# Four modulation units of layer one and two of layer two leave the mixer and stand behind its output matrices and the router's logits

## The chip, the core and the metric

The kernel runs on one core of a Trainium2 chip. The core has five engines that run side by side and meet only at semaphores: TensorE (PE, matrix products), VectorE (DVE), ScalarE (ACT), GpSimd (POOL) and SyncE (SP), which here issues nearly all DMAs. The metric is the device time of one execution in microseconds (us). The kernel before takes 1405.37 us, the median of 3 runs (1404.73 to 1405.46).

## The reference, cut to what matters

Two layers run over 256 tokens of 1024 channels. A conditioning vector `c` gives six modulation vectors per layer; each layer has a token mixer, a norm, a mixture of experts and a second norm.

```python
c_act = jax.nn.silu(c)
for l in range(DEPTH):
    mod = jnp.einsum('bd,dn->bn', c_act, w_ada[l]) + b_ada[l]          # (1, 6144)
    shift1, scale1, gate1, shift2, scale2, gate2 = jnp.split(mod[:, None, :], 6, axis=-1)
    u = x * (1.0 + scale1) + shift1
    h = token_mixer(u, ...)      # w_in (1024 x 7168), three branches, three gates, w_o
    x = layer_norm(ALPHA * x + gate1 * h, ln1_g[l], ln1_b[l])
    u = x * (1.0 + scale2) + shift2
    h = grouped_moe(u, ...)      # router: top 1 group of 4, top 2 of its 4 experts; 16 experts
    x = layer_norm(ALPHA * x + gate2 * h, ln2_g[l], ln2_b[l])
```

`w_ada[l]` is 1024 x 6144. What counts here is when each of its parts is needed: `shift1` and `scale1` of layer two not before layer one is over, `gate2` not before the end of the experts of its own layer.

## The kernel before, in words

All weights come from HBM in units of 1024 x 512 float32 (2 MB). The ring in SBUF has six slots. In the mixer slots 0 to 3 hold raw units; slots 4 and 5 hold `w_hi`, the rounded high half of a unit, written by ACT (L617), and POOL writes the low half `w_lo` over the raw unit (L478). In the expert stage all six slots hold raw expert weights, three (w1, w3, w2) for each of two experts.

`MIXER_UNITS` (L87) is the order in which SP loads the units, `MIXER_ORDER` (L95) the order in which PE uses them. A unit `("in"|"gate"|"branch"|"o", n)` is a product with the 256 tokens: 96 matmuls at L1346, or L1343 where the tokens stand still; each high and low half counts, so it is three matmuls for every tile. A unit `("ada", n)` is one twelfth of the modulation: its `("sum", n)` is 8 matmuls in four 32-column quarters of the array (`partial_sums`, L1319), the copy of the result to `ada_sum` is made by DVE (`ada_unit`, L783), and its `("ada", n)` is a few matmuls that fold the partitions (L1305 for the gate rows 4, 5, 10, 11; L1309 or L1312 for the others), after which DVE stores the part (`ada_out`). Units 0 to 3 in the mixer of layer one are shift1 and scale1 of layer two; units 10 and 11 are gate2 of the layer itself. Products, sums and folds take turns in six banks of PSUM (0 to 5); banks 6 and 7 belong to the convolution, which DVE runs in the mixer (`conv31`, L832). Before PE fills a bank it waits until the use six turns earlier was drained (`open_bank`, L1287).

After `("o", 0)` and `("o", 1)` DVE adds the residual (L884, L885, L887), ACT takes the root (`deviation`, L601), DVE normalises (L871), PE transposes (`turn2`, L1359), computes the router's logits (L1457, L1464), DVE does the routing up to the mask (L1148), PE ranks the tokens (L1471 to L1475), sets the four banks in which the experts' sums are gathered to zero (L1482), and gathers the sorted tokens by a product with one-hot rows (L1490), once DVE has made those (L1173, L1176). Then the experts run (L1527 first). Beside this POOL subtracts for `x_lo` (L530), writes zeros into four tiles (L531 to L534), and DVE makes the experts' inputs. I call the stretch from the end of `o` to the first expert the gap; there is one in each layer.

SP issues its DMAs in program order. Behind the mixer's units it issues the six weights of experts 0 and 1, each as soon as the last use of its slot is over (`mixer_left`, L435), then waits for the experts' block counts.

## Time and profile before

| | |
|---|---|
| median of 3 runs | 1405.37 us |
| the profiled execution | 1403.9 us, its span 1402.1 us |
| PE busy, PE weight load busy | 1248.3 us (89%), 984.2 us (70%) |
| DVE, ACT, POOL busy | 644.4, 435.5, 590.0 us |
| chain of waits that ended last | PE 70%, DMA 13%, DVE 9%, ACT 3% of the span |
| granted clock of PE, mean | 0.946 |
| HBM read | 382.03 MB |
| mixer of layer one | 43 to 414 us |
| gap, then experts of layer one | 414 to 462 us, 462 to 725 us |
| mixer of layer two | 738 to 1093 us |
| gap, then experts of layer two | 1093 to 1137 us, 1137 to 1389 us |

The profile is of one execution. A row of the chain of waits says at which time which instructions held up what came after; a row of a timeline says when they ran, and in square brackets how long the engine had been idle and what ended that. A granted clock of 1.00 is 2.4 GHz on TensorE, 0.50 is 1.2 GHz.

### The profile page before, as it was taken

Reading aid. Unit: us, or ns where it says so; the run is one execution under the profiler, and the core shown is the slowest. Engines: PE = TensorE matmul, PEld = TensorE weight load, DVE = VectorE, ACT = ScalarE, POOL = GpSimd, SP = SyncE. Lnnn points to the kernel's source line nnn. Section 1 sums busy time; section 2 is a strip of 40 time slices with the busy share of each in tenths; the row PEclk is TensorE's granted clock in tenths of the full one; section 3 lists DMA queues with packets and bytes.
Section 4 is the critical chain, followed back from the end, with each engine's and each line's share of the span. In section 5 each row is a group of like instructions: output and inputs, shape, how many; then the busy total and the mean of one; then the engine's idle time right before and its main releaser. Section 6 shows DMA issues by size and latency. Waiting matters only on the chain.

```text
span 1402.1 us, 22844 instructions
## 1 busy us (share of the span) xinstructions
PE 1248.3 (89%) x9024; PEld 984.2 (70%) x9025; DVE 644.4 (46%) x1270; ACT 435.5 (31%) x571; POOL 590.0 (42%) x273
## 2 busy tenths in 40 slices
PE   6799999999986788889979999999999589798884
PEld 2788999999974455555538989999998455455552
DVE  0275887351245332222352858773156642323225
ACT  0344433445512111112134442444562111212111
POOL 0697976676832100000035978677886120000000
PEclk7799999999996899999989999999999699999997
DMA  9876575657753699998937567656365639979990
GB/s 350 327 282 238 203 271 209 240 181 271 284 201 127 239 422 422 422 421 338 389 124 263 206 214 280 246 182 240 130 223 199 240 156 424 422 293 427 419 403 30
DMA packets 113828, 384.06 MB, mean 274 GB/s; under 512 B 4640, under 2 KB 4896, under 8 KB 104544
## 3 DMA queue, kind: packets, MB, share of 16 engines
q1 hardware_dynamic: 111776, 371.82, 69.4%
q0 software_dynamic: 1984, 11.27, 2.1%
q8 instruction: 50, 0.82, 0.3%
q14 instruction: 18, 0.15, 0.0%
HBM read 382.03 MB, written 1.05 MB: 273 GB/s over the span
## 4 chain that ended last, share of the span: by engine, by line
PE 70%; DMA 13%; DVE 9%; ACT 3%; issue 2%; SPq 2%; POOL 1%; DVEq 0%; ACTq 0%
PE bank L1346 33%; PE bank L1527 14%; DMA ring<-in_w 10%; PE bank L1550 7%; PE bank L1343 6%; PE bank L1507 3%; PE bank L1319 2%; DVE x_tok L896 2%; DMA ring<-in_w_in 1%; PE bank L1490 1%; PE bank L1422 1%; ACT w_hi L617 1%; DMA ring<-in_w_gate 1%; PE bank L1482 1%; DVE bank L832 1%
## 5 line engine op out<-in xcount | busy, mean ns | idle before, releaser
L478 POOL TENSOR_TENSOR w_lo<-ring,w_hi 128x1024 fp32r<-128x1024 f32 x224 | 545.6, 2477 | 450.9 <-ACT w_hi L617 445.9
L617 ACT ACTIVATE w_hi<-ring 128x1024 fp32r<-128x1024 f32 x224 | 224.8, 1052 | 396.4 <-DMA ring<-in_w_in 191.9
L1346 PE MATMUL bank<-u_hi,w_hi 128*128 128x256 f32 x1152 | 332.5, 289 | 14.3 <-DVE u_lo L913 11.4
L1346 PE MATMUL bank<-u_lo,w_hi 128*128 128x256 f32 x1152 | 327.5, 284 | 0.0
L1346 PE MATMUL bank<-u_hi,w_lo 128*128 128x256 f32 x1152 | 327.4, 284 | 0.0
L1527 PE MATMUL bank<-ring,shared 128*64 128x256 f32 x2240 | 262.9, 395 | 51.4 <-issue 34.6
L1527 PEld LDWEIGHTS bank<-ring,shared 128*64 128x64 f32 x2240 | 181.9, 143 | 143.6 <-issue 65.0
L1346 PEld LDWEIGHTS bank<-u_hi,w_hi 128*128 128x128 f32 x1152 | 222.7, 193 | 25.2 <-DVE u_lo L913 9.0
L1346 PEld LDWEIGHTS bank<-u_lo,w_hi 128*128 128x128 f32 x1152 | 222.8, 193 | 1.1 <-issue 1.0
L1346 PEld LDWEIGHTS bank<-u_hi,w_lo 128*128 128x128 f32 x1152 | 222.7, 193 | 0.0
L832 DVE SCALAR_TENSOR_TENSOR bank<-shared,chan_sb,bank 128x256 f32<-128x256 f32 x464 | 184.0, 480 | 0.4 <-DVE shared L1021 0.2
L1550 PE MATMUL bank<-ring,shared 128*64 128x512 f32 x560 | 127.9, 598 | 8.9 <-ACT shared L726 8.9
L1243 DVE TENSOR_TENSOR shared<-bank,shared 128x256 f32<-128x256 f32 x35 | 14.9, 425 | 172.7 <-PE bank L1527 172.7
L1550 PEld LDWEIGHTS bank<-ring,shared 128*64 128x64 f32 x560 | 37.1, 136 | 77.2 <-issue 60.0
L730 ACT ACTIVATE shared<-bank 64x512 f32<-64x512 f32 x70 | 41.4, 591 | 131.8 <-PE bank L1550 131.4
L1346 PE MATMUL bank<-y_hi,w_hi 128*128 128x256 f32 x256 | 72.8, 284 | 0.0
L1346 PE MATMUL bank<-y_hi,w_lo 128*128 128x256 f32 x256 | 71.3, 279 | 0.0
L726 ACT ACTIVATE shared<-bank 128x256 f32<-128x256 f32 x35 | 13.4, 383 | 166.8 <-PE bank L1539 166.8
L1204 DVE TENSOR_SCALAR y_two_hi<-shared,slot_gate 128x1024 fp32r<-128x1024 f32 x37 | 27.9, 753 | 78.9 <-ACT shared L730 78.8
L1319 PE MATMUL bank<-ring,c_col 128*32 128x512 f32 x384 | 51.5, 662 | 10.5 <-DMA ring<-in_w_ada 10.5
L723 ACT ACTIVATE shared<-bank 128x256 f32<-128x256 f32 x35 | 13.4, 383 | 127.8 <-PE bank L1527 127.8
L1346 PEld LDWEIGHTS bank<-y_hi,w_hi 128*128 128x128 f32 x256 | 48.1, 188 | 3.0 <-issue 3.0
(219 smaller groups left out, 1534.1 us busy)
## 6 DMA issues: line engine op xcount, KB each, us to landing
ring<-in_w SPq DMA_DIRECT2D x96, 2048.0 KB, 14.6
ring<-in_w_in SPq DMA_DIRECT2D x28, 2048.0 KB, 9.8
ring<-in_w_ada SPq DMA_DIRECT2D x24, 2048.0 KB, 8.8
ring<-in_w_gate SPq DMA_DIRECT2D x12, 2048.0 KB, 8.9
ring<-in_w_branch SPq DMA_DIRECT2D x12, 2048.0 KB, 8.0
ring<-in_w_o SPq DMA_DIRECT2D x4, 2048.0 KB, 8.8
shared<-in_rows POOLq DMA_DIRECT2D x3, 1024.0 KB, 5.1
row_buf<-in_rows POOLq DMA_DIRECT2D x3, 1024.0 KB, 7.3
```

Of the source, the lines that this page charges most:

```text
L478: nc.gpsimd.tensor_tensor(w_lo[:, u % RAW, chunk(c), :], w_raw(u)[:, chunk(c), :], w_hi[:, m % 2, chunk(c), :], ALU.subtract).then_inc(w_l ...
L617: nc.scalar.activation(w_hi[:, m % 2, chunk(c), :], w_raw(u)[:, chunk(c), :], ACT.Copy).then_inc(w_hi_ready, 1)
L730: ins = nc.scalar.activation(y_two[q * BLOCK:(q + 1) * BLOCK, h * HALF:(h + 1) * HALF], ps_y[h * BLOCK:(h + 1) * BLOCK, :], ACT.Copy)
L832: v.scalar_tensor_tensor(out=y_b[:, k, :] if j == CV_TAPS - 1 else acc, in0=cv_in[:, k, j:j + T], scalar=chan_at(l, CV_W + j, k), in1=acc, ...
L896: v.tensor_tensor(x_tok[:, t, :], x_tok[:, t, :], norm_in[:, row, :], op).then_inc(signal, 1)
L1204: v.tensor_scalar(y_parts[0][:], y_two, slot_gate[:, 0:1], None, ALU.mult).then_inc(y_split, 1)
L1319: ins = mm(ps[q * QUAD:(q + 1) * QUAD, :], c_col[:, k, :], w[:, k, :], start=(k < P // QUAD), stop=(k >= KD - P // QUAD), skip_group_check ...
L1343: ins = mm(banks[i][:], a[:, k, i * P:(i + 1) * P], w[:, k, :], **flags)
L1346: ins = mm(banks[i][:, j * T:(j + 1) * T], w[:, k, at_m * P:(at_m + 1) * P], a[:, k, :], **flags)
L1507: ins = mm(moe_sum[t][h][:], picked[:, t * P:(t + 1) * P], part[:, h * HALF:(h + 1) * HALF], start=False, stop=(last is not None and n == ...
L1527: ins = mm(ps[h * BLOCK:(h + 1) * BLOCK, 0:T], xe[:, k, :], w[:, k, h * T:(h + 1) * T], start=(k == 0), stop=(k == KD - 1))
L1550: ins = mm(ps_y[h * BLOCK:(h + 1) * BLOCK, :], turned[:, c * P + half * BLOCK:c * P + (half + 1) * BLOCK], w[:, f, h * HALF:(h + 1) * HALF ...
```

## The change

In layer one the units 2, 3, 10 and 11, in layer two the units 10 and 11 (there are no units 0 to 3 there) leave their places between the mixer's products.

- Units 2 and 3 (`BEHIND`) are the last of the mixer's list. SP loads them into raw slots behind the `o` units; PE makes both sums and both folds right behind `("o", 1)`, ahead of the wait for the norm. ACT copies the sums, one ahead of the root and one behind it; DVE stores them between the norm's rows and the turn.
- Units 10 and 11 (`LATE`) are loaded into slots 4 and 5 as soon as the `o` products no longer read `w_hi` there, ahead of the experts' weights. PE makes both sums behind the logits, in banks 6 and 7; ACT copies them behind the exponential; PE makes the folds behind the ranks, in the same banks; DVE stores them after it has made the positions, ahead of its part of the gathered tokens.
- PE's zero products come ahead of the ranks now, not behind them. POOL writes its four zeros as soon as `("o", 1)` is done, ahead of `x_lo`.
- The banks are handed out by `place_banks`: six in turn as before, fixed ones for the ranks (5), the late sums and folds (6, 7) and the gathered tokens (4 to 7). PE waits for the use before in the same bank.

PE in the mixer of layer one, around `mix` (L1411 before, L1437 now), and further on at the mean and the variance (L1422, L1448); of the 96 matmuls of each product one or two rows stand here. First before:

```order
L1346 MATMUL bank<-u_hi,w_lo 128x256
L1319 MATMUL bank<-ring,c_col 32x512 x8
L1411 MATMUL bank<-shared 128x128 x16
L1346 MATMUL bank<-u_hi,w_hi 128x256
...
L1305 MATMUL bank<-ada_sum,ones 128x512
...
L1319 MATMUL bank<-ring,c_col 32x512 x8
...
L1305 MATMUL bank<-ada_sum,ones 128x512
...
L1319 MATMUL bank<-ring,c_col 32x512 x8
L1422 MATMUL bank<-shared,mean_w 128x256 x8
```

And now:

```order
L1372 MATMUL bank<-u_hi,w_lo 128x256
L1437 MATMUL bank<-shared 128x128 x16
L1372 MATMUL bank<-u_hi,w_hi 128x256
...
L1345 MATMUL bank<-ring,c_col 32x512 x8
L1448 MATMUL bank<-shared,mean_w 128x256 x8
```

The sums and folds of units 10 and 11 are gone from here; the sum of unit 0 ahead of the mean has stayed.

PE in the gap of layer one, from the last product with `w_o` (`merged_hi`) to the first matmul of the gathered tokens (`onehot`), before:

```order
L1343 MATMUL bank<-w_lo,merged_hi 128x512
L1359 MATMUL bank<-ident,x_tok 128x128 x16
L1457 MATMUL bank<-u_ch,router_sb 32x256 x8
L1464 MATMUL bank<-quad_sum,shared 128x16 x2
L1471 MATMUL bank<-shared,prec 128x16
...
L1475 MATMUL bank<-shared,ones 128x16
L1482 MATMUL bank<-shared 128x512 x4
L1490 MATMUL bank<-onehot,x_hi 128x512
```

And now:

```order
L1369 MATMUL bank<-w_lo,merged_hi 128x512
L1345 MATMUL bank<-ring,c_col 32x512 x16
L1338 MATMUL bank<-ones,ada_sum 128x1 x8
L1385 MATMUL bank<-ident,x_tok 128x128 x16
L1483 MATMUL bank<-u_ch,router_sb 32x256 x8
L1490 MATMUL bank<-quad_sum,shared 128x16 x2
L1345 MATMUL bank<-ring,c_col 32x512 x16
L1505 MATMUL bank<-shared 128x512 x4
L1510 MATMUL bank<-shared,prec 128x16
...
L1331 MATMUL bank<-ada_sum,ones 128x512 x2
L1527 MATMUL bank<-onehot,x_hi 128x512
```

Two sums and two folds stand behind the output product, two sums and the zeros (L1505) between the logits and the ranks (L1510), two folds behind the ranks. In layer two the first two rows of additions are absent.

ACT in the gap of layer one, from the merged halves to the router's exponential, before:

```order
L700 ACTIVATE merged_hi<-bank 128x512 x2
L601 ACT_TABLE_LOAD
L601 ACTIVATE std<-aggr,eps 128x2
L572 ACTIVATE u_ch<-bank,mod 128x256 x4
L705 ACTIVATE x_hi<-x_tok 128x1024 x2
```

And now:

```order
L729 ACTIVATE merged_hi<-bank 128x512 x2
L631 ACTIVATE ada_sum<-bank 128x512
L624 ACT_TABLE_LOAD
L624 ACTIVATE std<-aggr,eps 128x2
L631 ACTIVATE ada_sum<-bank 128x512
L595 ACTIVATE u_ch<-bank,mod 128x256 x4
L736 ACTIVATE x_hi<-x_tok 128x1024 x2
```

The copy of the first sum stands ahead of the table load for the root, the second behind the root.

The diff, cut to its core (the tables are shown by one line each, the deleted calls of units 2, 3, 10 and 11 by two):

```diff
-               ("branch", (1, 0)), ("ada", 3), ("branch", (1, 1)), ("o", 0), ("o", 1)]
+               ("branch", (1, 0)), ("branch", (1, 1)), ("o", 0), ("o", 1), ("sum", 2), ("sum", 3), ("ada", 2), ("ada", 3)]
...
+BEHIND, LATE = (2, 3), (10, 11)
+LATE_SLOT = {10: 4, 11: 5}
...
-MIX = [[len(range(s, len(units), RAW)) if s < RAW else 0 for s in range(RING)] for units in UNITS]
+MIX = [[len(range(s, len(units), RAW)) if s < RAW else 1 for s in range(RING)] for units in UNITS]
...
-    uses += [(("partial", 0), "dve"), (("logits", 0), "dve"), (("ranks", 0), "dve")]
+    uses += [(("partial", 0), "dve"), (("logits", 0), "dve")]
+    uses += [(("sum", n), "act") for n in LATE] + [(("ranks", 0), "dve")] + [(("ada", n), "dve") for n in LATE]
...
+FIXED_BANK = {("ranks", 0): 5, ("sum", 10): 6, ("sum", 11): 7, ("ada", 10): 6, ("ada", 11): 7}
+FIXED_BANK.update({("gather", k): GATHER_BANK + k % GATHER_BANKS for k in range(KD)})
...
+def place_banks(uses):
+
+    bank_of, freed_by, last, turn = {}, {}, {}, FIRST_BANK
+    for what, _ in uses:
+        if what in FIXED_BANK:
+            b = FIXED_BANK[what]
+        else:
+            b, turn = turn % BANKS, turn + 1
+        bank_of[what], freed_by[what], last[b] = b, last.get(b), what
+    return bank_of, freed_by
...
-                        unit_read(sp, l, UNIT[l][PRODUCTS[s - RING]])
+                        filled(sp, l, ("sum", {slot_n: n for n, slot_n in LATE_SLOT.items()}[s]))
...
+                for n in LATE:
+                    s = LATE_SLOT[n]
+                    unit_read(sp, l, UNIT[l][PRODUCTS[s - RING]])
+                    alone(sp)
+                    sp.dma_start(slot(s), ada_v[l][:, :, n * HALF:(n + 1) * HALF]).then_inc(unit_in[s], 16)
...
+                filled(pool, l, ("o", 1, 1))
+                nc.gpsimd.memset(y_two, 0.0).then_inc(moe_zeroed, 1)
+                nc.gpsimd.memset(turned, 0.0).then_inc(moe_zeroed, 1)
+                nc.gpsimd.memset(sorted_ch[:, :, SLOTS:SORTED], 0.0).then_inc(moe_zeroed, 1)
+                nc.gpsimd.memset(pick, 0.0).then_inc(moe_zeroed, 1)
                 for t in range(TT):
                     pool.wait_ge(x_hi_ready, TT * l + t + 1)
                     nc.gpsimd.tensor_tensor(x_lo[:, t, :], x_tok[:, t, :], x_hi[:, t, :], ALU.subtract).then_inc(x_lo_ready, 1)
...
+            def copy_sum(l, n):
+
+                if ("sum", n) not in USE[l]:
+                    return
+                filled(act, l, ("sum", n))
+                nc.scalar.activation(ada_sum[:, n % 2, :], bank(l, ("sum", n))[:], ACT.Copy).then_inc(drained["act"], 1)
...
+                copy_sum(l, BEHIND[0])
                 deviation(l, 1)
+                copy_sum(l, BEHIND[1])
                 turn(l, "turn2", 0, SHIFT2, SCALE2)
...
                 nc.scalar.activation(r_small[:, 1], r_small[:, 0], ACT.Exp).then_inc(exp_ready, 1)
+                for n in LATE:
+                    copy_sum(l, n)
...
-                ada_unit(l, 10)
...
-                ada_out(l, 10)
...
                 norm_rows(l, 1, x_tok, None, None, None, ln1_done)
+                for n in BEHIND:
+                    ada_out(l, n)
                 turn(l, "turn2", SHIFT2, SCALE2)
...
                 v.tensor_scalar(small(POS), small(POS), -1.0, None, ALU.add).then_inc(pos_step, 1)
+                for n in LATE:
+                    ada_out(l, n)
+                after_drain(dve, l, ("ada", LATE[0]))
                 for k in range(1, KD, 2):
                     filled(dve, l, ("gather", k))
...
+                for n in LATE:
+                    s = LATE_SLOT[n]
+                    ps = open_bank(l, ("sum", n))
+                    pe.wait_ge(unit_in[s], 16 * (LOADS_BEFORE[l][s] + 1 + (s < NEXT)))
+                    partial_sums(slot(s), ps)
+
+                pe.wait_ge(moe_zeroed, 4 * (l + 1))
+                after_drain(pe, l, ("turn2", KD // 2 - 2))
+                after_drain(pe, l, ("logits", 0))
+                for t in range(TT):
+                    for h in range(2):
+                        mm(moe_sum[t][h][:], turned[:, 0:P], y_two[:, h * HALF:(h + 1) * HALF], start=True, stop=False, skip_group_check=True)
+
                 ps = open_bank(l, ("ranks", 0))
...
+                for n in LATE:
+                    ps = open_bank(l, ("ada", n))
+                    after_drain(pe, l, ("sum", n))
+                    ada(n, ps)
```

## Rows read from the trace of the kernel before

**Rows 1.** Page, part 5: busy us, mean ns of one, idle before it

```profile
L478 POOL TENSOR_TENSOR w_lo<-ring,w_hi 128x1024 fp32r<-128x1024 f32 x224 | 545.6, 2477 | 450.9 <-ACT w_hi L617 445.9
```

**Rows 2.** Chain of waits, mixer of layer one: start us, us, what

```profile
232.05 0.70 DVE ada_sum L783
...
244.58 0.86 PE bank L1305 x2
245.44 11.50 PE bank L1346 x96
256.94 1.85 PE bank L1319 x16
...
379.93 0.79 PE bank L1312 x8
```

**Rows 3.** Timeline of PE around the mix: start us, us, engine, what

```profile
226.44 1.93 PE L1319 MATMUL bank<-ring,c_col 128*32 128x512 f32 x16
228.29 4.01 PE L1411 MATMUL bank<-shared 128*128 128x128 f32 x32
232.84 0.35 PE L1346 MATMUL bank<-u_hi,w_hi 128*128 128x256 f32 x1 [0.53 <-DVE ada_sum L783]
```

**Rows 4.** Timeline of PE, gap of layer one

```profile
419.75 3.68 PE L1359 MATMUL bank<-ident,x_tok 128*128 128x128 f32 x16 [5.42 <-DVE x_tok L871]
...
427.13 1.00 PE L1464 MATMUL bank<-quad_sum,shared 128*128 128x16 f32 x4 [0.63 <-DVE shared L1109]
434.51 0.58 PE L1471 MATMUL bank<-shared,prec 128*128 128x16 f32 x2 [6.38 <-DVE shared L1148]
```

**Rows 5.** Chain of waits, gap of layer one

```profile
437.32 6.14 PE bank L1482 x8
443.47 7.84 PE bank L1490 x32
```

**Rows 6.** Chain of waits, gap of layer two

```profile
1106.28 1.02 PE bank L1464 x4
...
1113.66 0.58 PE bank L1471 x2
...
1116.47 6.19 PE bank L1482 x8
```

**Rows 7.** Timeline of ACT, gap of layer one

```profile
394.26 1.28 ACT L601 ACT_TABLE_LOAD   x1
417.63 0.29 ACT L601 ACTIVATE std<-aggr,eps 128x2 f32<-128x2 f32 x1 [22.09 <-DVE aggr L862]
```

**Rows 8.** Timeline of DVE, gap of layer one

```profile
428.61 0.80 DVE L1115 TENSOR_TENSOR shared<-shared 128x32 f32<-128x32 f32 x1
...
430.13 0.19 DVE L1119 TENSOR_TENSOR shared<-shared 128x32 f32<-128x32 f32 x1
...
440.11 1.41 DVE L1176 SCALAR_TENSOR_TENSOR onehot<-shared,onehot 128x512 fp32r<-128x512 f32 x2
```

**Rows 9.** Windows, PE alone: from:to, us, busy, granted clock, DMA share, GB/s

```profile
16.00:38.00 22.00, 18.08 (x80) 0.50 1.06 378
```

**Rows 10.** The same view, two windows of 1 us and one of 4

```profile
418.00:419.00 1.00, 0.00 (x0) 0.71 0.91 377
...
442.00:443.00 1.00, 1.00 (x4) 0.85 0.00 0
...
721.00:725.00 4.00, 4.00 (x35) 1.00 0.00 0
```

**Rows 11.** Timeline of PE at the start of the program

```profile
27.41 3.64 PE L1319 MATMUL bank<-ring,c_col 128*32 128x512 f32 x16
```

**Rows 12.** Timeline of POOL, gap of layer one

```profile
424.65 4.71 POOL L530 TENSOR_TENSOR x_lo<-x_tok,x_hi 128x1024 fp32r<-128x1024 f32 x2 [27.97 <-ACT x_hi L705]
429.31 0.52 POOL L531 MEMSET shared<- 128x512 f32 x1
```

**Rows 13.** Timeline of PE, first matmuls of the first expert

```profile
461.97 4.45 PE L1527 MATMUL bank<-ring,shared 128*64 128x256 f32 x20 [10.68 <-DVE shared L1220]
```

More of the change, by code:

```diff
@@ L96 @@
                ("sum", 6), ("in", 2), ("ada", 6), ("in", 4), ("sum", 7), ("in", 3), ("ada", 7), ("in", 5), ("sum", 8), ("in", 10),
-               ("ada", 8), ("in", 11), ("sum", 9), ("in", 0), ("ada", 9), ("in", 1), ("sum", 10), ("mix", 0), ("gate", (0, 0)),
-               ("ada", 10), ("gate", (0, 1)), ("sum", 11), ("branch", (0, 0)), ("ada", 11), ("branch", (0, 1)), ("sum", 0),
+               ("ada", 8), ("in", 11), ("sum", 9), ("in", 0), ("ada", 9), ("in", 1), ("mix", 0), ("gate", (0, 0)),
+               ("gate", (0, 1)), ("branch", (0, 0)), ("branch", (0, 1)), ("sum", 0),
                ("mean", 0), ("gate", (2, 0)), ("ada", 0), ("var", 0), ("gate", (2, 1)), ("sum", 1), ("branch", (2, 0)),
-               ("ada", 1), ("branch", (2, 1)), ("sum", 2), ("gate", (1, 0)), ("ada", 2), ("gate", (1, 1)), ("sum", 3),
-               ("branch", (1, 0)), ("ada", 3), ("branch", (1, 1)), ("o", 0), ("o", 1)]
+               ("ada", 1), ("branch", (2, 1)), ("gate", (1, 0)), ("gate", (1, 1)),
+               ("branch", (1, 0)), ("branch", (1, 1)), ("o", 0), ("o", 1), ("sum", 2), ("sum", 3), ("ada", 2), ("ada", 3)]
 assert PRODUCTS == [u for u in MIXER_ORDER if u in PRODUCTS]
@@ L133, in bank_uses @@
         elif what in ("mean", "sum", "ada"):
-            uses.append(((what, n), "dve"))
+            uses.append(((what, n), "act" if what == "sum" and n in BEHIND else "dve"))
         elif what == "var":
@@ L388, in bank @@
         def bank(l, what):
-            if what[0] == "gather":
-                return psum[GATHER_BANK + what[1] % GATHER_BANKS]
-            return psum[(USE[l][what] + FIRST_BANK) % BANKS]
+            return psum[BANK_OF[l][what]]
         block = ctx.enter_context(nc.Block())
@@ L625, in _ @@
                 for n in (4, 5) if l else ():
-                    filled(act, l, ("sum", n))
-                    nc.scalar.activation(ada_sum[:, n % 2, :], bank(l, ("sum", n))[:], ACT.Copy).then_inc(drained["act"], 1)
+                    copy_sum(l, n)
                 if l:
@@ L802, in ada_out @@
             def ada_out(l, n):
-                if ("ada", n) not in UNIT[l]:
+                if ("ada", n) not in USE[l]:
                     return
@@ L1475, in _ @@
                 fill(("ranks", 0), mm(ps[:, 2 * EXPERTS:3 * EXPERTS], ones[:], mask[:, 1], start=False, stop=True))
-                pe.wait_ge(moe_zeroed, 4 * (l + 1))
-                after_drain(pe, l, ("turn2", KD // 2 - 2))
-                after_drain(pe, l, ("ranks", 0))
-                for t in range(TT):
-                    for h in range(2):
-                        mm(moe_sum[t][h][:], turned[:, 0:P], y_two[:, h * HALF:(h + 1) * HALF], start=True, stop=False, skip_group_check=True)
+                for n in LATE:
+                    ps = open_bank(l, ("ada", n))
+                    after_drain(pe, l, ("sum", n))
+                    ada(n, ps)
                 for k in range(KD):
```

27 lines of the change are left out of this document (7 added, 20 removed).

## The prediction

> **What bounds the kernel now.** I read the chain of waits first. TensorE holds 70% of it, and in both mixers it is a string of products of some 11.5 us each with the sums and folds of the modulation between them [rows 2]. So what PE does between two products there is on the path. The timeline of PE around the mix showed the one exception: after the mix PE stood 0.53 us until DVE had copied a sum [rows 3]. Then I read the timelines of PE, DVE, ACT and POOL in the two gaps. There PE is mostly idle and slow: the output product ends at 414.33 (419.75 less 5.42), PE waits 5.42 us for the norm, does turn, router and logits until 428.13, waits 6.38 us for the mask, ranks, and then spends 6.14 us on the zero products [rows 4, 5]. The one-hot rows are ready at 441.52 (440.11 + 1.41) [rows 8], 1.95 us before the zeros end at 443.47; so the zeros, not the routing, release the gathering. Last I read the granted clock in windows: the mean of 0.71 from 418 to 419 puts its fall at 418.4, 4.1 us after the output product, and the 0.85 from 442 to 443 its rise at 442.3, 5.0 us after the zero products began [rows 10].
>
> **Part one, the mixers.** A sum costs PE 1.85 us, the fold of a gate row 0.86, that of a shift or scale 0.79 [rows 2].
> Layer one: units 2 and 3 give back 2 x (1.85 + 0.79) = 5.28 us. Unit 11 gives 1.85 + 0.86 = 2.71, the fold of unit 10 0.86. The sum of unit 10 does not give its 1.85: without it the mix starts at 226.5 and ends near 230.5, but the second half of the next product's banks is the one of the product before the mix, which DVE drains at 231.8, just ahead of the copy at 232.05 [rows 2, 3]. PE starts the next product at about 231.9 and not at 232.84, a gain of 0.93. Together 9.8 us.
> Layer two has units 10 and 11 alone, and the same 5.35 us between the end of the product and that drain: 0.93 + 0.86 + 2.71 = 4.5 us.
> The sum is -14.3 us. It could be less if PE then waited elsewhere, since each product now follows the one before with less time for ACT and POOL. A unit costs POOL four instructions of 2.48 us, 9.9 us against PE's 11.5 [rows 1, 2], so I leave the sum as it is and keep 4 us of doubt.
>
> **Part two, loads.** The expert weights no longer start early. Before, the first ones went out while the last products ran; now six of them stand behind the two late units, the second of which waits for the end of `o` at 414.3. At the 378 GB/s of the start [rows 9] a unit of 2.1 MB takes 5.6 us, so the second late unit is in by 420, expert 0 has its three by about 437 and expert 1 by about 454. Expert 0 starts at 461.97 and expert 1 only behind it [rows 13]: the loads are covered by 25 us. The late sums are wanted at 427, after their units. Cost 0. If the cover were gone each unit late would cost 5.6 us.
>
> **Part three, the norm of layer one.** ACT now copies sum 2 ahead of the root. The sum ends at 414.33 + 1.85 = 416.2, the copy takes 0.6 to 0.7 more (DVE's takes 0.70 [rows 2]), and the table load of 1.28, which ran at 394 and cost nothing, follows it: the root starts at 418.1 and not at 417.63 [rows 7]. That is +0.5 us for norm, turn and all behind. The sums themselves run from 414.35 to 418.05, in PE's idle 5.42 us. The second fold ends before the turn can start.
>
> POOL's zeros move beside the residual. In the trace a two-input operation of DVE waits while POOL subtracts (0.80 us at 428.61 beside `x_lo`), and the same kind of operation takes 0.19 at 430.13 beside the zeros [rows 8, 12]; I take no cost. The Trainium skill (GPSIMD Engine Reference, section 1, Specifications) says that the engine shares its SBUF interfaces with VectorE and contends with instructions of two SBUF inputs or in a two-port mode. By that rule the norm's scaling could be held by up to the length of the zeros, some 2 us (four writes, 0.52 for 512 columns), if they met; but they end near 416.7 and the scaling starts after 418, so the sum stays.
>
> **Part four, PE in front of the ranks.** This is where the change can cost. Behind the logits stand two sums and the zeros, and the ranks wait for all of them. A sum takes 1.85 at full clock and 3.64 at half [rows 2, 11]; the zeros take 6.14 when nearly all at half [rows 5] and four times 0.86, 3.45, at full. So the queue is 7.15 us long at full clock and 14.2 at half, against 6.38 us in which PE waited there. What decides is when the clock comes back. The nearest rows: it came back 5.0 us into the zeros, and sums at full clock held it (721 to 725, clock 1.00) [rows 10]; against that, at the start of the program it stayed at 0.50 for 22 us with PE 18.08 us busy, in sums of 3.64 with small folds between [rows 9, 11]. The stretch now is unbroken, so I take the rise at 4.6 us into it.
> Layer two: the sums start at 1107.3. Sum one ends at 1110.9, the clock rises at 1111.9, sum two ends at 1113.3, the zeros at 1116.7. The ranks start there and not at 1113.66 [rows 6], but at full clock they take 1.1 us less (an estimate: five matmuls, the first 0.58 at half clock, make some 2.3 together), and from their start to the one-hot rows it was 7.0 us (434.51 to 441.52), so now 5.9: gathering starts at 1122.6 against 1122.66. Nothing lost, nothing won.
> Layer one: sums 2 and 3 keep the clock up till about 422, so most of the turn that starts at 420.2 runs at full speed and the logits end at 427.0. With the same steps the zeros end at 436.4 and gathering starts at 442.3 against 443.47: -1.2 us with the 0.5 of the table load in it.
>
> **Part five, the gathering.** Before, it ran at full clock, 7.84 us, since the zeros ran right up to it [rows 5, 10]. Now PE has 1.1 us of ranks, 1.7 of folds and then 3 us idle ahead of it. It costs 0 if the clock holds and 2.5 us if it falls (5 us at half speed). I take 2.3, nearer to the fall, since the ranks are thin and the start of the program shows a fall at partly busy PE. DVE stores the two gate rows ahead of its gathered tokens; bank 6 is wanted after two of the eight parts, 2.0 us into the gathering; DVE has some 1.1 us of small operations left after the one-hot rows, then 0.70 for the row, so it is drained at 1.8, and bank 7 at 2.5 for 2.9. No wait.
> The Trainium skill (TensorE: Matmul & The Clock Gate, "HAM oscillation") has it that idle gaps between bursts send TensorE back to half clock and each burst then starts slow. The trace agrees with it at 418.4. By that rule taken strictly both gatherings start at half, as I have priced.
>
> **Sum.** Mixers -14.3; gap one -1.2 + 2.3 = +1.1; gap two 0 + 2.3 = +2.3; together -10.9. Against the profiled execution, 1403.9: 1393.0. The median of the runs lies 1.5 above that execution, so 1394.4 us.
>
> **Rivals.**
> A: sums in quarters of the array do not lift the clock; the zeros alone do. For it the start of the program, against it 721 to 725. Layer two: sums until 1114.6, zeros until 1120.5, gathering at 1126.4, +3.8 and +2.5; layer one +2.7 and +2.5. Together +11.5 - 14.3 = -2.8: 1402.6.
> B, the slower side: half clock through the whole gap, gathering included. Queue 14.2 us from 1107.3 or 428.6, ranks at half: gathering starts 5.8 us late in layer two and 6.4 in layer one, and takes 15.7 instead of 7.84. That is 27.8 in both: 1418.9. It decides from 7.15 us per gap on. For it the 22 us at 0.50; against it that the clock rose in a dense stretch of 5 us in both gaps.
> C: the clock holds through gap one and rises at once in gap two. Then the queue of gap one runs from 425.7 to 432.9 and the mask, held a little by `x_lo`, is the later at 433.7; gathering starts 5.9 us on, at 439.6 (-3.9). In gap two it is 1107.3 + 7.15 + 5.9 = 1120.3 (-2.4). With no cost in the gathering: -20.6, 1384.8.
> D: the mixer gives back 4 us less, because ACT or POOL becomes late between the closer products: 1398.4. For it that a unit's place in the stream shrinks from up to 14.2 us (11.50 + 1.85 + 0.86) to 11.5, with POOL at 9.9; against it that PE waited for neither engine with the places as they were.
>
> **Chances.** Forecast (1390 to 1399) 0.66, A 0.15, B 0.04, C 0.08, D 0.07. A measurement of this kernel can tell 0.2%, 2.8 us, from no change, so A stands on the edge, and I give it half to faster and half to the same. Faster 0.88, same 0.07, slower 0.05. The range that holds 8 in 10 is 1389 to 1403, from short of C up to A.
>
> **What would show it.** Right: in the mixers no L1305 pair or sum from the mix to the mean but that of unit 0, PE idle about 1.4 us after the mix, `o` ending 9.8 us earlier in layer one; two sums at full speed right behind `o`; the root about 0.5 us later after it; the clock at 1.00 before the zeros end; ranks starting 2 to 3 us after the mask in gap two; the first part of the gathering at half clock. Wrong: a wait for a DMA ahead of the late sums or of expert 0, zeros at half clock to their end (A, B), a mixer that has shrunk by clearly less than its sums (D), or DVE's scaling (L871) longer than before beside POOL.

## The result

The changed kernel takes 1386.72 us (median of 4 runs, 1383.52 to 1387.95) against 1405.05 (4 runs, 1402.85 to 1405.46) for the kernel before: ratio 0.9874, 95% interval 0.9860 to 0.9888, or 18 us faster. The forecast was 1394.4 with a range of 1389 to 1403. The direction was right; the size was wrong, and the time lies outside the range. The profiled execution is the fastest of the four: 1383.52, with a span of 1381.8.

First the page: its share of the chain and its row of granted clock (tenths of full speed in 40 equal slices).

```profile
PEclk8799999999998999999989999999999889999998
...
PE 72%; DMA 13%; DVE 7%; ACT 3%; issue 3%; POOL 1%; SPq 0%; DVEq 0%; ACTq 0%
```

The mean clock of the span is 0.963, against 0.946 before; over all runs measured here it was 0.956 to 0.967 in the changed kernel and 0.946 to 0.959 in the one before. That is a first hint, and no more, that the time did not come from the mixers alone. The chain of waits behind the mix of layer one (start us, us, what):

```profile
227.25 0.70 DVE bank L976
...
231.11 0.70 DVE ya_lo L983
...
231.84 0.70 DVE ya_lo L983
...
232.63 45.88 PE bank L1372 x384
278.50 1.85 PE bank L1345 x16
```

This answers to [rows 2] and [rows 3]. The copy of a sum is gone, PE now waits for DVE's drain, and four products run in one piece of 45.88 us.

The timeline of PE in gap one (start us, us, engine, line, operation, count, and in brackets its idle time before and what ended it), which answers to [rows 4] and [rows 5]:

```profile
404.29 3.64 PE L1345 MATMUL bank<-ring,c_col 128*32 128x512 f32 x32
...
410.31 2.06 PE L1385 MATMUL bank<-ident,x_tok 128*128 128x128 f32 x16 [0.17 <-DVE x_tok L904]
413.52 1.07 PE L1483 MATMUL bank<-u_ch,router_sb 128*32 128x256 f32 x16 [1.15 <-ACT u_ch L595]
...
415.74 3.64 PE L1345 MATMUL bank<-ring,c_col 128*32 128x512 f32 x32
419.31 3.70 PE L1505 MATMUL bank<-shared 128*128 128x512 f32 x8
423.03 0.37 PE L1510 MATMUL bank<-shared,prec 128*128 128x16 f32 x2
...
424.14 1.96 PE L1331 MATMUL bank<-ada_sum,ones 128*128 128x512 f32 x4
429.12 0.61 PE L1527 MATMUL bank<-onehot,x_hi 128*128 128x512 f32 x1 [3.02 <-issue]
```

Everything up to the folds runs at full speed: turn 2.06 us (3.68 before), router 1.07 (1.93 before), two sums 3.64, ranks at 0.37 a pair (0.58 before). The ranks start as the mask comes. Gap two of the same execution:

```profile
1081.45 3.67 PE L1385 MATMUL bank<-ident,x_tok 128*128 128x128 f32 x16 [5.45 <-DVE x_tok L904]
1086.26 1.07 PE L1483 MATMUL bank<-u_ch,router_sb 128*32 128x256 f32 x16 [1.14 <-ACT u_ch L595]
...
1088.48 3.64 PE L1345 MATMUL bank<-ring,c_col 128*32 128x512 f32 x32
1092.05 3.70 PE L1505 MATMUL bank<-shared 128*128 128x512 f32 x8
1096.30 0.36 PE L1510 MATMUL bank<-shared,prec 128*128 128x16 f32 x2 [0.55 <-DVE shared L1175]
...
1102.38 0.79 PE L1527 MATMUL bank<-onehot,x_hi 128*128 128x512 f32 x1 [3.01 <-issue]
```

Here the turn is slow, but the router behind it is already fast, so the clock came back before the late sums. Windows give the clock itself (us, busy time and count of PE, PEld, DVE, ACT, POOL, then the granted clock, DMA share, GB/s):

```profile
404.00:430.00 26.00, 20.80 (x143) 10.83 (x142) 19.37 (x64) 9.19 (x14) 6.92 (x6) 1.00 1.03 413
430.00:434.00 4.00, 4.00 (x12) 3.35 (x12) 2.12 (x4) 0.87 (x2) 0.00 (x0) 0.57 1.03 438
...
1079.00:1085.00 6.00, 3.55 (x16) 3.27 (x16) 2.98 (x7) 2.01 (x5) 0.00 (x0) 0.50 1.07 421
1085.00:1102.00 17.00, 12.06 (x75) 5.19 (x74) 12.64 (x43) 4.82 (x7) 4.79 (x2) 0.99 1.02 425
1102.00:1106.00 4.00, 3.62 (x9) 2.93 (x10) 2.42 (x10) 0.78 (x1) 0.00 (x0) 0.57 0.98 418
```

In gap one the clock stood at full until 430; before, it fell at 418.4 [rows 10]. In both gaps it fell during PE's 3 us of idle time behind the folds or within 1 us after it, and part of the gathering ran at 1.2 GHz.

### The profile page after: what moved, and what is told of

Read it like the earlier page. It is cut to its first block, busy times and chain, and to the rows that moved or that the text cites. A ratio compares the mean times of both kernels' runs of the same rounds, so it can differ in the third digit from the quotient of the medians.

```text
span 1381.8 us, 22852 instructions
## 1 busy us (share of the span) xinstructions
PE 1234.3 (89%) x9024; PEld 978.6 (71%) x9025; DVE 641.6 (46%) x1264; ACT 441.6 (32%) x577; POOL 592.7 (43%) x273
## 4 chain that ended last, share of the span: by engine, by line
PE 72%; DMA 13%; DVE 7%; ACT 3%; issue 3%; POOL 1%; SPq 0%; DVEq 0%; ACTq 0%
PE bank L1372 35%; PE bank L1564 14%; DMA ring<-in_w 11%; PE bank L1587 7%; PE bank L1369 6%; PE bank L1544 3%; PE bank L1345 2%; DVE x_tok L929 2%; PE bank L1527 1%; DMA ring<-in_w_in 1%; DMA ring<-in_w_ada 1%; PE bank L1448 1%; ACT shared L759 1%; POOL w_lo L501 1%; ACT w_hi L647 1%
## 5 line engine op out<-in xcount | busy, mean ns | idle before, releaser
L647 ACT ACTIVATE w_hi<-ring 128x1024 fp32r<-128x1024 f32 x224 | 227.8, 1054 | 380.4 <-DMA ring<-in_w_in 184.3
L1564 PE MATMUL bank<-ring,shared 128*64 128x256 f32 x2240 | 260.0, 392 | 51.9 <-issue 35.0
L1234 DVE TENSOR_SCALAR y_two_hi<-shared,slot_gate 128x1024 fp32r<-128x1024 f32 x37 | 27.9, 753 | 78.4 <-ACT shared L763 78.3
```

Of the source, the lines that this page charges most:

```text
L647: nc.scalar.activation(w_hi[:, m % 2, chunk(c), :], w_raw(u)[:, chunk(c), :], ACT.Copy).then_inc(w_hi_ready, 1)
L1234: v.tensor_scalar(y_parts[0][:], y_two, slot_gate[:, 0:1], None, ALU.mult).then_inc(y_split, 1)
L1564: ins = mm(ps[h * BLOCK:(h + 1) * BLOCK, 0:T], xe[:, k, :], w[:, k, h * T:(h + 1) * T], start=(k == 0), stop=(k == KD - 1))
```

## The experiments

Two theories. One: what moved the gaps is TensorE's clock. The sums behind `o` and behind the logits run in what was its idle time and keep the granted clock up or bring it back sooner, so turn, router, zeros and ranks take less. Two: the gaps got shorter by their order, since the zeros left the path between ranks and gathering.

One profiled execution of each kernel is not enough here, since the clock changes at other places in another execution. So the stages of all of them stand in one table, from the first to the last row of each stage in PE's timeline, in us. "Start" is from the end of the last output product to the first matmul of the gathering (in the kernel before, and where zeros or fillers run right up to it, that one is issued 0.4 to 0.6 us early, into their tail), "length" that of the gathering, "total" from the output product to the first expert.

| kernel | end of `o`, layer one | gap one: start, length, total | experts, layer one | mixer, layer two | gap two: start, length, total | span |
|---|---|---|---|---|---|---|
| before | 414.33 | 28.57, 8.39, 47.64 | 259.54 | 362.34 | 28.62, 8.38, 43.09 | 1402.1 |
| zeros first | 414.81 | 27.30, 10.12, 48.11 | 260.09 | 361.63 | 26.27, 10.48, 42.83 | 1401.8 |
| hold only | 414.23 | 24.14, 8.17, 42.99 | 263.95 | 362.10 | 26.54, 8.38, 41.01 | 1397.7 |
| behind only | 408.70 | 25.98, 10.19, 46.84 | 259.99 | 361.96 | 26.30, 10.64, 43.03 | 1395.5 |
| late only | 410.16 | 26.33, 9.63, 46.63 | 259.52 | 356.26 | 28.35, 8.19, 42.61 | 1389.2 |
| changed | 404.36 | 24.76, 9.64, 45.07 | 260.43 | 357.10 | 26.38, 9.60, 42.07 | 1381.8 |
| changed, second | 404.63 | 27.54, 8.18, 46.40 | 259.15 | 356.90 | 27.29, 10.65, 44.03 | 1385.9 |
| changed, third | 403.81 | 26.19, 10.59, 47.45 | 260.32 | 357.24 | 28.35, 8.17, 42.61 | 1384.5 |
| zeros behind | 403.50 | 24.74, 8.23, 43.64 | 260.46 | 357.23 | 26.33, 8.23, 40.65 | 1378.1 |
| late dropped | 404.54 | 26.76, 10.69, 48.13 | 261.38 | 356.97 | 26.25, 9.56, 41.90 | 1385.4 |
| behind dropped | 403.93 | 26.93, 8.20, 45.80 | 261.47 | 357.89 | 28.39, 8.19, 42.65 | 1385.6 |
| fill `o` | 404.10 | 27.94, 8.39, 47.01 | 261.22 | 357.00 | 25.80, 8.39, 40.28 | 1382.6 |
| fill `o`, second | 404.39 | 27.98, 8.37, 47.03 | 258.04 | 357.18 | 25.79, 8.40, 40.27 | 1380.7 |
| fill both | 403.60 | 26.13, 8.18, 44.98 | 262.11 | 357.48 | 24.23, 8.19, 38.50 | 1381.0 |

**Late only.** Units 2 and 3 back in the mixer.

```diff
-... ("branch", (1, 0)), ("branch", (1, 1)), ("o", 0), ("o", 1), ("sum", 2), ("sum", 3), ("ada", 2), ("ada", 3)]
+... ("sum", 2), ("gate", (1, 0)), ("ada", 2), ("gate", (1, 1)), ("sum", 3), ("branch", (1, 0)), ("ada", 3), ...
```

> Units 2 and 3 of layer one are back in the mixer as before; units 10 and 11 stay in the gaps of both layers. The two sums that ran right behind the output product are gone from gap one. Theory one (the sums behind `o` keep the granted clock up through gap one): the clock falls a few us after `o`, the turn takes about 3.7 us again and not 2.06, and from the end of `o` to the gathering gap one takes about 26.5 us, as gap two of the changed kernel does, not 24.8. With mixers of about -5.3 in each layer and the gaps at -1 each the time is about 12.5 us under the kernel before. Theory two (gap one got shorter because the zeros left the path, whatever the clock): from `o` to the gathering 24.8 us still or less, since ScalarE has no copy and table load in front of the root, and the time is about 14.5 us under before.

Measured: 1390.93 against 1404.35, ratio 0.9906 (0.9890 to 0.9922), 13 us faster. The start of the gathering in gap one is where theory one had it:

```profile
415.58 3.68 PE L1385 MATMUL bank<-ident,x_tok 128*128 128x128 f32 x16 [5.42 <-DVE x_tok L902]
420.39 1.07 PE L1483 MATMUL bank<-u_ch,router_sb 128*32 128x256 f32 x16 [1.14 <-ACT u_ch L595]
...
422.61 3.64 PE L1345 MATMUL bank<-ring,c_col 128*32 128x512 f32 x32
...
436.49 0.73 PE L1527 MATMUL bank<-onehot,x_hi 128*128 128x512 f32 x1 [3.01 <-issue]
```

The turn is slow again and the gathering starts 26.33 us after `o`. But the router and the late sums run at full speed: the clock came back in the turn, as in gap two of the changed kernel.

**Behind only.** Units 10 and 11 back in the mixers; the zeros stay ahead of the ranks.

```diff
-... ("in", 1), ("mix", 0), ("gate", (0, 0)),
+... ("in", 1), ("sum", 10), ("mix", 0), ("gate", (0, 0)), ("ada", 10), ("gate", (0, 1)), ("sum", 11), ...
-BEHIND, LATE = (2, 3), (10, 11)
+BEHIND, LATE = (2, 3), ()
```

> Units 10 and 11 are back in the mixers of both layers; units 2 and 3 of layer one stay behind `o`; the zero products stay ahead of the ranks. Theory one (clock): the turn of gap one stays at 2.06 us, since the two sums still run in front of it; but behind the logits only the zeros run, so the clock falls before the gathering or early in it: the gathering takes 10 to 14 us and not 9.6. Mixers -5.4 in layer one, 0 in layer two, gap one -4.3 plus 2 to 6 of gathering, gap two -2 to +2: about 7 us under before, 4 to 10. Theory two (order): gap one -2.5, gap two -2: about 10 us under before.

Measured: 1395.91, ratio 0.9939 (0.9926 to 0.9953), 8.6 us faster; between the two forecasts. The gathering took 10.19 us as theory one said, but its first step failed:

```profile
408.63 3.64 PE L1348 MATMUL bank<-ring,c_col 128*32 128x512 f32 x32
...
414.65 2.83 PE L1388 MATMUL bank<-ident,x_tok 128*128 128x128 f32 x16 [0.17 <-DVE x_tok L904]
418.62 1.94 PE L1486 MATMUL bank<-u_ch,router_sb 128*32 128x256 f32 x16 [1.14 <-ACT u_ch L595]
```

Two sums stood behind `o` at full speed, and the clock still fell inside the turn. So the sums do not hold it by themselves; this became the question of the last runs.

**Zeros first.** All units in the mixer; only the zero products ahead of the ranks.

It is both edits above together: the mixers' lists are those of the kernel before, and `LATE` is empty.

> Only the order of the gap changes: all units are in the mixer as before, the zero products stand ahead of the ranks and GpSimd's zeros right behind `o`. Theory two (order): the zeros run in the time in which TensorE waited for the mask, so each gap is shorter by what they stood in the path, up to 1.95 us, and this alone brings the -2.5 and -1.0 us of the gaps: 3 to 4 us under before. Theory one (clock): the mean clock is no better than before, the turn 3.7 us; with the zeros gone from in front of the gathering, about 5 us of thin work stand ahead of it and it runs partly or fully at half clock, 10 to 15.7 us and not 7.84: the same as before to 8 us above it.

Measured: 1403.53 against 1404.35 (11 and 15 runs), ratio 0.9992 (0.9983 to 1.0002). The order alone gives nothing. The table says why: gathering starts 1.3 and 2.4 us earlier and takes 1.7 and 2.1 longer.

```profile
427.34 3.67 PE L1508 MATMUL bank<-shared 128*128 128x512 f32 x8 [0.37 <-DVE shared L1142]
...
442.11 0.79 PE L1530 MATMUL bank<-onehot,x_hi 128*128 128x512 f32 x1 [4.83 <-issue]
```

PE is idle for 4.83 us ahead of the gathering where the zeros used to stand. Where those zeros ran right up to the gathering (before, and "zeros behind" below) it ran at full clock.

**Zeros behind.** The changed kernel with the zeros behind the late folds.

```diff
-                pe.wait_ge(moe_zeroed, 4 * (l + 1))
-                ...
                 ps = open_bank(l, ("ranks", 0))
                 ...
                     ada(n, ps)
+                pe.wait_ge(moe_zeroed, 4 * (l + 1))
+                ...
```

> The changed kernel with the four zero products of each layer behind the folds of units 10 and 11, right in front of the gathering, and not ahead of the ranks. They fill the 3 us in which TensorE waited for the one-hot rows with the clock about to fall. Theory one (clock): the gathering runs at full clock and takes 7.84 us, not 9.64, in both layers; against that the zeros end up to 0.7 us after the one-hot rows at full clock, and TensorE waits some 3.5 us for the mask with nothing to do. Net -2 us to +1 against the changed kernel, so 17 to 20 us under before. If the wait of 3.5 us lets the clock fall at once, the zeros run at half, the gathering starts 3 to 4 us late in each layer and the time is some 12 us under before. Theory two (order): +0.7 us per gap, 17 us under before.

Measured: 1385.16 (1379.85 to 1389.25), ratio 0.9873 (0.9855 to 0.9892); not to be told from the changed kernel in time. In the trace the gathering is at full clock in both gaps (8.23 us), with the zeros up against it:

```profile
425.06 3.60 PE L1519 MATMUL bank<-shared 128*128 128x512 f32 x8
428.24 0.66 PE L1527 MATMUL bank<-onehot,x_hi 128*128 128x512 f32 x1
```

**Late dropped.** Units 10 and 11 are not computed at all.

```diff
-BEHIND, LATE = (2, 3), (10, 11)
+BEHIND, LATE = (2, 3), ()
...
```

> The changed kernel without units 10 and 11 (not computed: the gate on the experts' sum is its bias alone): no late loads, sums, folds or copies. It has some 6.6 us less work on TensorE in each gap. Theory one (the time of a gap is set by the chain through turn, mask and one-hot rows at the clock it gets): nothing is gained; TensorE is idle before the ranks and some 5 us before the gathering, which then runs 10.2 us instead of 9.6, as in the runs where only the zeros stood there. Time from that of the changed kernel to 1.5 us above it: 17 to 18.5 us under before. Theory two (the late work lies on the path): each gap is shorter by up to 2 us, 20 to 22 us under before.

Measured: 1387.23, ratio 0.9886 (0.9863 to 0.9909): 16 us faster than before and no faster than the changed kernel. Leaving the late sums and folds out of each gap (3.64 and 1.96 us at full clock) gains nothing. That does not put them off the path: in four of the six gaps of the changed kernel's three executions the ranks start 0.8 to 2.2 us behind the mask, held up by the sums and the zeros. Here PE waited for the mask (0.68 and 1.99 us), but the zeros took 6.57 and 5.26 us and not 3.70, PE stood idle for 4.83 us ahead of the gathering and not 3.02, and the gathering took 10.69 and 9.56 us. By the rows of this one execution the clock took back what the missing work gave. Gap one even took 48.13 us; again the clock fell in the turn (3.44 us).

**Behind dropped.** Units 2 and 3 of layer one are not computed at all.

```diff
-... ("o", 0), ("o", 1), ("sum", 2), ("sum", 3), ("ada", 2), ("ada", 3)]
+... ("o", 0), ("o", 1)]
```

> The changed kernel without units 2 and 3 of layer one (not computed: the second norm's shift and scale lack what they add). 5.7 us of TensorE's work behind `o` and two copies are gone. Theory one (the sums behind `o` keep the clock up): with TensorE idle for 5.4 us after `o` the turn takes 3.7 us and not 2.06, and the gathering starts 26.3 us after the end of `o` and not 24.8; less work, and about 1 us more time than the changed kernel: 16.5 to 17.5 us under before. Theory two (they only cost the 0.5 us of the copy and table load): 0.5 us less than the changed kernel, 19 us under before.

Measured: 1388.70, ratio 0.9901 (0.9879 to 0.9924), where the changed kernel had 0.9874 and later 0.9864. Less work and not a gain; that it is a loss the overlapping intervals do not settle. The trace shows the turn at 3.40 us and the start at 26.93.

**Hold only.** "Zeros first" with fillers: no unit moved, six matmuls that nobody reads behind `o`, five ahead of the gathering, in both layers. The profile counts each of them as two (x12, x10).

```diff
+                ps = open_bank(l, ("turn2", 0))
+                for i in range(6):
+                    mm(ps[:], ones[:], ada_sum[:, 0, :], start=True, stop=True)
                 pe.wait_ge(ln1_done, TT * (l + 1))
...
+                ps = open_bank(l, ("gather", 0))
+                for i in range(5):
+                    mm(ps[:], turned[:, 0:P], y_two[:, 0:HALF], start=True, stop=True)
```

> All units in the mixer as before and the zeros ahead of the ranks; in addition six matmuls of 512 columns that nobody reads, behind `o` in both layers, and five of them between the ranks and the gathering. The clock alone, without any work moved. Theory one (clock): turn 2.06 and router 1.07 us in both gaps, the gathering starts 24.3 us after `o` (29.1 before) and takes 7.84: gap one 42.8 and not 47.6, gap two 38.2 and not 43.1, the time 9 to 10 us under before. If the fillers hold the clock in some of the places only, 3 to 7 us under. Theory two (order and shorter mixers are all): as the run with the zeros first, 0 to 1 us under before, or above it by what the fillers push back.

Measured: 1396.82 against 1403.78, ratio 0.9945 (0.9924 to 0.9966): 7 us faster with 22 useless matmuls and no unit moved. Gap one and gap two:

```profile
414.06 5.31 PE L1482 MATMUL bank<-ada_sum,ones 128*128 128x512 f32 x12
419.65 2.06 PE L1388 MATMUL bank<-ident,x_tok 128*128 128x128 f32 x16 [0.28 <-DVE x_tok L902]
...
438.37 0.60 PE L1537 MATMUL bank<-onehot,x_hi 128*128 128x512 f32 x1 [0.45 <-issue]
...
1097.76 2.05 PE L1388 MATMUL bank<-ident,x_tok 128*128 128x128 f32 x16 [0.29 <-DVE x_tok L902]
...
1110.40 0.36 PE L1516 MATMUL bank<-shared,prec 128*128 128x16 f32 x2 [3.11 <-DVE shared L1179]
...
1111.93 7.50 PE L1529 MATMUL bank<-shared 128*128 128x512 f32 x10
```

In gap one start and length are close to those that theory one gave (24.14 and 8.17, against 24.3 and 7.84), though the clock fell there too, in the zeros (5.09 us): PE still had 1.65 us to wait for the mask behind them. In gap two the turn is fast too, but PE then stood 3.11 us until the mask, the clock fell in the ranks, and the five fillers took 7.50 us, pushing the gathering back by 2.4. Gap two came to 41.0 us, where theory one had 38.2 with the clock held throughout. A filler in front of something can cost as much as it saves. "Zeros first" is the same kernel without the fillers, and against it they are worth some 6 us; this is the clearest support for theory one.

**Fill `o`.** "Zeros behind" with six such matmuls behind `o` in layer two.

```diff
+                if l:
+                    ps = open_bank(l, ("turn2", 0))
+                    for i in range(6):
+                        mm(ps[:], ones[:], ada_sum[:, 0, :], start=True, stop=True)
...
```

> The changed kernel with the zeros right in front of the gathering in both layers and, in layer two, six matmuls of 512 columns that nobody reads behind `o`. Theory one (clock): in layer two the turn takes 2.06 us as in layer one, the gathering starts 25.0 us after `o` and takes 7.9, so gap two is about 39 us and not 40.6 (zeros behind alone) or 42.1 (changed kernel). The time is 1.5 us under that with the zeros behind alone, 20 to 21 us under before. Theory two: no different from the changed kernel, 18 us under before.

> The kernel with the zeros in front of the gathering and the fillers behind `o` in layer two, once more beside the changed kernel. Theory one: turn of layer two 2.06 us again, 2 to 4 us faster than the changed kernel of the same chip. Rival: the earlier 3.2 us between them came from different chips, no difference here.

Measured: 1383.54, ratio 0.9857 (0.9836 to 0.9879), and again 1385.17, 0.9874 (0.9855 to 0.9892). The turn of layer two took 2.05 and 2.06 us, but the ranks then waited 3.7 us for the mask and the clock fell again in the folds, so gap two came to 40.3 and not 39. In gap one the same wait (3.63 and 3.67 us) cost more: the clock fell in the ranks, and the gap took 47.0 us, against 43.64 with "zeros behind", where PE waited 2.01 us. The second time the changed kernel was measured beside it, at 1383.68, and there was no gain; the expectation of 2 to 4 us was wrong.

**The changed kernel again, twice.**

> The changed kernel once more, for a second profiled execution of its own. In two of the five profiled executions with two sums behind `o` the clock fell inside the turn of gap one (turn 2.83 and 3.44 us), in three it held (2.06). Theory one as it now stands (the sums behind `o` make it likely, not certain, that the clock holds): turn 2.06 with the gathering 24.8 us after `o`, or turn 2.8 to 3.7 with it 26.3 to 26.9 us after; the time within 2 us of 1386.7. Theory two (the clock holds in this kernel always): turn 2.06, 24.8 us.

> The changed kernel a third time, for one more profile: the same as for the one before it. If the clock holds always, turn 2.06 us and the gathering 24.8 us after `o`; if the hold is only likely, the turn may take 2.8 to 3.7 us and the gathering start 26.3 to 26.9 us after `o`.

Measured: 1383.68 (1383.34 to 1387.67), ratio 0.9864 (0.9847 to 0.9882), and one run of 1386.24. The second execution:

```profile
410.58 3.48 PE L1385 MATMUL bank<-ident,x_tok 128*128 128x128 f32 x16 [0.17 <-DVE x_tok L904]
...
417.62 5.07 PE L1345 MATMUL bank<-ring,c_col 128*32 128x512 f32 x32
422.62 3.70 PE L1505 MATMUL bank<-shared 128*128 128x512 f32 x8
```

The same program, and the clock fell in the turn, was back in the router (1.07 us), fell again at the logits and came back in the late sums. The third execution kept the turn (2.05 us) and lost the clock behind it:

```profile
409.76 2.05 PE L1385 MATMUL bank<-ident,x_tok 128*128 128x128 f32 x16 [0.18 <-DVE x_tok L904]
...
415.19 5.34 PE L1345 MATMUL bank<-ring,c_col 128*32 128x512 f32 x32
```

In gap two of the third execution the late sums were slow as well, and the ranks (L1510) came 2.2 us later than the mask would have let them (DVE L1175; where PE waits for the mask, the ranks start some 0.34 us after the start of that row, 1095.96 and 1096.30 in the first execution):

```profile
1091.60 5.13 PE L1345 MATMUL bank<-ring,c_col 128*32 128x512 f32 x32
...
1097.72 0.19 DVE L1175 TENSOR_TENSOR shared<-shared 128x32 f32<-128x32 f32 x1
...
1100.21 0.29 PE L1510 MATMUL bank<-shared,prec 128*128 128x16 f32 x2
```

So the clock does not hold in this kernel always, and one execution explains nothing here by itself. With two sums behind `o` the turn ran at full clock in 6 of 9 executions; with nothing there in 0 of 4 (3.31 to 3.68 us; layer one; and in 0 of 10 in layer two, 3.42 to 3.68 us); with the six fillers, which leave PE only 0.3 us ahead of the turn, in 5 of 5 (both layers).

**Fill both.** The changed kernel with three fillers between folds and gathering, and six behind `o` in layer two.

```diff
...
+                ps = open_bank(l, ("gather", 0))
+                for i in range(3):
+                    mm(ps[:], turned[:, 0:P], y_two[:, 0:HALF], start=True, stop=True)
```

> The changed kernel with the zeros ahead of the ranks, as it has them, three matmuls of 512 columns that nobody reads between the folds and the gathering in both layers, and six behind `o` in layer two. Now TensorE has no idle stretch above some 1.2 us from `o` to the gathering except 5.4 us of nothing in neither layer. Theory one (clock): turn 2.06 and gathering 7.9 in both layers; gap one 24.8 + 7.9 + 10.7 = 43.4, gap two 24.3 + 7.9 + 6.1 = 38.3, where the changed kernel's execution had 45.1 and 42.1: about 5 us under it, 2 us under the kernel with the zeros behind. Rival (the fillers push back what follows as much as the clock gives): within 1.5 us of the kernel with the zeros behind, on either side.

Measured: 1382.94 (1382.60 to 1383.39), ratio 0.9856 (0.9838 to 0.9874). Gap two is what theory one gave:

```profile
1082.66 2.05 PE L1385 MATMUL bank<-ident,x_tok 128*128 128x128 f32 x16 [0.29 <-DVE x_tok L904]
...
1088.08 3.64 PE L1345 MATMUL bank<-ring,c_col 128*32 128x512 f32 x32
1091.65 3.70 PE L1508 MATMUL bank<-shared 128*128 128x512 f32 x8
...
1098.27 2.74 PE L1526 MATMUL bank<-shared 128*128 128x512 f32 x6
1101.45 0.60 PE L1534 MATMUL bank<-onehot,x_hi 128*128 128x512 f32 x1 [0.44 <-issue]
```

38.50 us, the shortest gap of all. Gap one came to 44.98 and not 43.4, since the clock fell behind the router there. Its median is only 0.7 us under that of the changed kernel measured beside it, with overlapping intervals, so no version here is shown to be faster than the changed kernel. Its four runs lie within 0.8 us, where those of the changed kernel spread over 4.3.

The two gaps of "fill both" together are 5.7 us shorter than the mean of the changed kernel's three executions (83.5 against 89.2). Its span is only 3.1 us under their mean and its median only 0.7 us under that of the changed kernel, so most of the gain in the gaps does not show in the time. In its execution the experts of layer one took 262.11 us against a mean of 259.97. The same stage took 258.04 in one execution and 263.95 in another, with the same instructions; windows over it, in "fill `o`" second and in "hold only":

```profile
451.00:709.00 258.00, 229.03 (x1599) 136.47 (x1600) 78.03 (x175) 48.20 (x84) 1.81 (x2) 0.98 0.92 374
```

```profile
457.00:721.00 264.00, 234.77 (x1600) 138.61 (x1600) 78.72 (x176) 49.32 (x84) 2.91 (x1) 0.96 0.90 366
```

The clock is 0.98 against 0.96 over some 260 us. Whether a denser gap makes the expert stage slower, or these are chance falls, stays open: one execution each does not tell.

## Why the prediction was wrong in size

The mean of the changed kernel's three executions is a span of 1384.07, 18.0 under the 1402.1 of before. By stage, from the table: mixer one -10.1, gap one -1.3, experts one +0.4, turn into layer two -0.4, mixer two -5.3, gap two -0.2, the rest -1.2. The forecast had -9.8, +1.1, 0, 0, -4.5, +2.3, 0. So the mixers gave 15.3 us and the two gaps 1.5. The kernel before has one profiled execution and its runs lie between 1399.96 and 1407.08 us; the 1.5 us is less than what one gap differs between executions of the changed kernel (45.07 to 47.45), and is not shown to be a gain of the change.

- **Mixers: right, a little small.** Units 2 and 3 give 5.8 us (predicted 5.28) and units 10 and 11 4.3 in layer one (4.5), by one execution each; over all executions all four give 10.4 (9.8) and the two of layer two 4.9 (4.5). That the sum of unit 10 gives only 0.93 us, since PE then waits for DVE's drain, held: the next product started 0.21 us earlier in the trace although the product before the mix ended 0.70 later. What was left out, though small: products that follow one another directly are a little shorter (four in 45.88 us, against 11.74 + 11.50 + 11.64 + 11.30 = 46.18 in the trace of before). Rival D is out.
- **Loads: right.** No wait for a late unit, and the first expert starts 10.67 to 10.69 us behind the gathering in gap one in all fourteen executions, with the loads as before or behind.
- **Copy and table load: right.** In layer one the turn starts 5.95 us after `o` in all nine executions with units 2 and 3 behind it, and 5.42 in the other five; the ACT rows are 0.60 of copy and 1.28 of table load.
- **GpSimd's zeros beside DVE: right.** With them moved and nothing behind `o` the turn still starts after 5.42 us. They and the norm's scaling never met, as forecast: in the first execution the zeros end 2.2 us after `o` and the scaling starts 4.4 us after it. So no run here shows what the scaling would have lost beside them.
- **PE in front of the ranks (part four): the step that failed.** "I take the rise at 4.6 us into it": the late sums would run at half clock, two in 6.0 us in layer two. They took 3.64, 5.34 and 5.13 us there and 3.64, 5.07 and 5.34 in layer one. A sum pair wholly at half would take 7.3, so the slow pairs ran at half clock for 2.9 to 3.4 us (an estimate: twice what they took above 3.64), and in the first execution the clock was at full before them. The forecast took the place of the fall and of the rise from one execution and moved them along with the program. Start of the gathering: predicted 27.9 us after `o` in layer one and 29.2 in layer two, measured on average 26.2 and 27.3, so 1.8 us missed in each gap. The queue did hold up the ranks, but by less: they start 0, 0.8 and 1.5 us behind the mask in layer one and 0, 1.0 and 2.2 in layer two, where the forecast had some 3. Rival C's mechanism (the clock holds, or rises at once) is what the first execution shows up to the gathering, and its chance was too small. That its 1384.8 stood within 2 us of the median is partly luck: it had -6.3 us for the two gaps, which gave 1.5 on average, and the mixers and the untouched stages made up for part of that.
- **The gathering (part five): right in kind, too dear.** Predicted 2.3 us on 7.84 in each gap. Measured lengths are 8.2 at full clock and 9.6 to 10.7 where it fell; the changed kernel's mean is 9.47 in both gaps. It came through at full clock in two gaps of six. The mean stands 0.7 us under the forecast's 10.1 in each gap. The forecast counts the start and the length of before from the end of the zeros, the rows count from the first matmul; so their sum, 2.5 us missed in each gap, is firmer than the two parts.

The two gap terms make 5.0 us of the 7.1 missed between forecast and mean span, the mixers 1.0, and the rest is the length of the stages that the change does not touch, which differs that much between executions of one program. Rivals A and B (sums of a quarter of the array do not lift the clock) are out: in ten gaps the pair of sums took 4.99 to 5.34 us, begun at half clock or fallen to it, and what followed ran at full.

The Trainium skill (TensorE: Matmul & The Clock Gate, "HAM oscillation") was weighed in the prediction for both gatherings. The runs agree that an idle stretch ahead of a burst costs clock (3.0 us idle, then 0.57 in the window), but not in each execution: in two of the changed kernel's six gaps the gathering ran at full clock behind the same 3.0 us. So the prediction's reading, that by this rule taken strictly both gatherings start at half, was too strong. Its Part 1 also has it that the same kernel meets the change of clock at different points from run to run, and the three executions of this kernel are such a case.

## What to carry over

On a path where TensorE waits for other engines, its speed in each burst depends on what it did in the microseconds before; work that keeps it busy there can shorten the gap (the fillers of "hold only": 6 us of the program), and work taken out of it (the zeros ahead of the gathering) can cost what it gave. Price such a stretch at both clocks, weigh them as chances over several profiled executions, and give the range both ends: one trace shows one of them. Here fillers that ended right at the turn held the clock in 5 of 5 gaps; fillers that themselves met a slow clock pushed the burst back.

## What the hardware showed unexpectedly

- Filler matmuls over the 5.4 us of the norm and ahead of the gathering, with the zeros ahead of the ranks and no unit moved, shorten gap one from 47.6 to 43.0 us and the program by 7 us; the zeros' place alone gave 0.8 us (ratio 0.9992), which is not clear of the noise.
- A turn of 16 transposes, wholly at half clock (3.67 us), was followed by a router at full clock in four gaps (gap two of the changed kernel's first two executions and of "late dropped", gap one of "late only"), and by one at half clock in others with the same instructions.
- GpSimd's four memsets beside VectorE's residual and statistics ahead of the norm cost nothing: 5.42 us from `o` to the turn with and without them.
- Where PE came to the mask at full clock and waited 3.1 to 4.0 us for it, the clock had fallen by the start of the ranks or fell in them or in the folds, in all six such gaps; where it waited 2.01 us or less, the ranks and what folds followed ran at full clock.
